# Taking turns between two PSUM banks for the two halves of a product

### What is the reference?

```python
x = x + jnp.concatenate([a_out, b_out], axis=-1) @ w_out          # output projection
s = jnp.einsum('bhld,bmhd->bhlm', q, mem_k) * X_HEAD_DIM ** -0.5
p = jax.nn.softmax(s, axis=-1)
o = jnp.einsum('bhlm,bmhd->blhd', p, mem_v).reshape(b, l, D_MODEL)
x = x + o @ w_o                                                   # attention's second product
...
a = jax.nn.silu(hg) * hu * gates[..., None]
y = jnp.einsum('tef,efd->td', a, w_down)                          # experts' down products
```

### What does the change do?

A new helper makes both halves at once: for each 128-row step it issues high by high for half 0 and half 1, then high by rest for both, then rest by high for both. Both banks are thus open at the same time, and the signals for the two halves come from the last two matmuls. The waits for free banks and for weights that stood ahead of the second half now stand ahead of both.

```diff
@@ front_stage, pe_program
         def out(s):
             pe.wait_ge(aT_ok, s + 1)
-            for h in range(2):
-                if h == 0 and s >= 1:
-                    pe.wait_ge(x1_ok, 2 * s - 1)
-                if s == 0:
-                    pe.wait_ge(rlo_ok, 4 * (5 + h))
-                hi, lo = PLACE[4 + h][1:]
-                last = split_product(pe, ps[:, 7 if h == 0 else 5, :],
-                                     [((cTh[:, c, :], cTl[:, c, :]), (hi[:, c, :], lo[:, c, :])) for c in range(KC)])
-                last.then_inc(out_ps, 1)
+            if s >= 1:
+                pe.wait_ge(x1_ok, 2 * s - 1)
+            else:
+                pe.wait_ge(rlo_ok, 4 * 6)
+            (h0, l0), (h1, l1) = (PLACE[4 + h][1:] for h in range(2))
+            split_halves(pe, (ps[:, 7, :], ps[:, 5, :]), out_ps,
+                         [((cTh[:, c, :], cTl[:, c, :]), ((h0[:, c, :], l0[:, c, :]), (h1[:, c, :], l1[:, c, :])))
+                          for c in range(KC)])
@@ attention_stage, pe_program
-        def out(t, n):
+        def out(t):
             pe.wait_ge(pT_ok, t + 1)
-            if t:
-                pe.wait_ge(x2_ok, 2 * t + n)
-            elif n == 0:
-                pe.wait_ge(x2_ok, 1)
-            split_product(pe, ps[:, 6 + n, :], [((pTh[:, j, :], pTl[:, j, :]), (VWh[j][:, n * 512:(n + 1) * 512],
-                                                                               VWl[j][:, n * 512:(n + 1) * 512]))
-                                                for j in range(KC)]).then_inc(out_ps, 1)
+            pe.wait_ge(x2_ok, 2 * t + 1)
+            half = lambda w, n: w[:, n * 512:(n + 1) * 512]
+            split_halves(pe, (ps[:, 6, :], ps[:, 7, :]), out_ps,
+                         [((pTh[:, j, :], pTl[:, j, :]), [(half(VWh[j], n), half(VWl[j], n)) for n in range(2)])
+                          for j in range(KC)])
...
+def split_halves(pe, outs, done, pairs):
+
+    for n, ((xh, xl), halves) in enumerate(pairs):
+        first, end = n == 0, n == len(pairs) - 1
+        for out, (wh, wl) in zip(outs, halves):
+            pe.matmul(out, xh, wh, start=first, stop=False)
+        for out, (wh, wl) in zip(outs, halves):
+            pe.matmul(out, xh, wl, start=False, stop=False)
+        for out, (wh, wl) in zip(outs, halves):
+            last = pe.matmul(out, xl, wh, start=False, stop=end)
+            if end:
+                last.then_inc(done, 1)
@@ experts_stage, pe_program
         def down(like, n, off, ready, free):
             pe.wait_ge(aT_ok, ready)
             pe.wait_ge(lo_ok[2], n)
-            for h in range(2):
-                if like >= 1:
-                    pe.wait_ge(y_ok, free[h])
-                split_product(pe, ps[:, 4 + h, :],
-                              [((aTh[:, c, :], aTl[:, c, :]), weights(2, off, c * D + h * 512))
-                               for c in range(FC)]).then_inc(dn_ps, 1)
+            if like >= 1:
+                pe.wait_ge(y_ok, free[1])
+            split_halves(pe, (ps[:, 4, :], ps[:, 5, :]), dn_ps,
+                         [((aTh[:, c, :], aTl[:, c, :]), [weights(2, off, c * D + h * 512) for h in range(2)])
+                          for c in range(FC)])
```

More of the change, by code:

```diff
@@ L1185, in pe_program @@
                 turn_scaled(pe, 0)
-            for n in range(2):
-                out(t, n)
+            out(t)
     return ((sp_early, sp_program), pool_program, (act_early, act_program), (dve_early, dve_program), (pe_early, pe_program))
```

### What does the profiler show before the change?

How to read it: one execution, slowest core, us unless ns; L and a number is a source line. 1 busy time by engine, 2 the same in 40 slices (tenths; PEclk the granted TensorE clock), 3 DMA queues, 4 the chain that set the end, 5 groups by cost and what they waited for, 6 DMA issues and landing times.

```text
span 984.5 us, 13630 instructions
## 1 busy us (share of the span) xinstructions
PE 914.6 (93%) x4762; PEld 741.7 (75%) x4762; DVE 455.8 (46%) x582; ACT 355.4 (36%) x521; POOL 235.5 (24%) x245
## 2 busy tenths in 40 slices
PE   6998999999999999989899999994699989999995
PEld 5787888888888867646688888873587877788874
DVE  5665221122212113432323332346968797877884
ACT  6854121112111112312322221345236575565652
POOL 0011000000000100000000110120335576877784
PEclk8999999999999999999999999996799999999998
DMA  9983001100110696662000003494368879786722
GB/s 379 379 299 118 22 33 43 43 22 23 43 43 7 238 404 283 271 242 104 4 1 0 1 14 149 163 346 155 92 201 332 332 263 348 247 305 226 268 65 89
DMA packets 42315, 162.34 MB, mean 165 GB/s; under 512 B 11945, under 2 KB 16425, under 8 KB 31736
## 3 DMA queue, kind: packets, MB, share of 16 engines
q1 hardware_dynamic: 25728, 129.32, 35.2%
q0 software_dynamic: 15216, 27.33, 8.0%
q10 hardware_dynamic: 1296, 4.72, 1.2%
HBM read 144.51 MB, written 44.71 MB: 192 GB/s over the span
## 4 chain that ended last, share of the span: by engine, by line
PE 71%; DVE 8%; DMA 8%; issue 5%; ACT 4%; POOL 2%; DVEq 1%; ACTq 1%; SPq 0%; POOLq 0%
PE ps L1637 12%; PE ps L1639 12%; PE ps L1638 12%; PE ps L565 5%; PE ps L567 5%; PE ps L566 5%; DMA acc_rows<-x,idxr 3%; PE ps L1052 3%; DMA t_ring<-in_vc 2%; ACT Wh L1805 2%; DMA x<-acc_rows,idx 2%; DVE Wl L1862 2%; PE ps L548 2%; PE ps L549 2%; PE ps L550 2%
## 5 line engine op out<-in xcount | busy, mean ns | idle before, releaser
L1862 DVE TENSOR_TENSOR Wl<-raw,Wh x45 | 102.8, 2295 | 40.4 <-ACT Wh L1805 40.4
L1805 ACT CAST Wh<-raw x45 | 85.4, 1910 | 14.1 <-issue 11.8
L1637 PE MATMUL ps<-Wh,e_xTh 128*128 (+1 forms) x216 | 87.7, 406 | 1.2 <-DVE e_xTl L1867 1.2
L565 PE MATMUL ps<-f_win_h,f_hTh 128*128 128x512 f32 x216 | 85.9, 398 | 0.6 <-DVE f_hTl L457 0.6
L1638 PE MATMUL ps<-Wl,e_xTh 128*128 (+1 forms) x216 | 85.1, 394 | 0.0
L1639 PE MATMUL ps<-Wh,e_xTl 128*128 (+1 forms) x216 | 84.9, 393 | 0.0
L567 PE MATMUL ps<-f_win_l,f_hTh 128*128 128x512 f32 x216 | 84.3, 390 | 0.0
L566 PE MATMUL ps<-f_win_h,f_hTl 128*128 128x512 f32 x216 | 84.1, 389 | 0.0
L274 POOL TENSOR_SCALAR f_st<-f_st 128x1 f32<-128x1 f32 x20 | 4.3, 217 | 269.9 <-ACT f_junk L354 223.2
L1723 POOL DMA_INDIRECT xg<-h_rows,idx x28 | 45.3, 1620 | 50.6 <-DVE idx L1582 29.2
L1637 PE MATMUL ps<-f_rg_h,f_cTh 128*128 128x512 f32 x144 | 56.7, 394 | 0.0
(11 more groups left out here) (318 smaller groups left out, 2012.4 us busy)
## 6 DMA issues: line engine op xcount, KB each, us to landing
raw<-in_w_e SPq DMA_DIRECT2D x48, 1024.0 KB, 6.9
t_ring<-in_kc SPq DMA_DIRECT2D x8, 1024.0 KB, 12.7
t_ring<-in_vc SPq DMA_DIRECT2D x8, 1024.0 KB, 8.5
f_win_raw<-in_w_in SPq DMA_DIRECT2D x3, 2048.0 KB, 22.7
f_xin<-in_x SPq DMA_DIRECT2D x9, 512.0 KB, 3.6
x_rows<-f_xin SPq DMA_DIRECT2D x9, 512.0 KB, 2.6
acc_rows<-x SPq DMA_DIRECT2D x9, 512.0 KB, 6.0
f_rg_raw<-in_w_out SPq DMA_DIRECT2D x2, 2048.0 KB, 10.1
```

The costliest lines, as they stand in the source:

```text
L565: pe.matmul(ps[:, bank, :], hTh[:, c, :], win_h[i][:, c, :], start=(c == 0), stop=False)
L1637: pe.matmul(out, xh, wh, start=(n == 0), stop=False)
L1805: act.copy(Wh[q][:, ds(off, PIECE)], raw[q][:, ds(off, PIECE)]).then_inc(hi_ok[q], 1)
L1862: dve.tensor_tensor(Wl[q][:, ds(off, PIECE)], raw[q][:, ds(off, PIECE)], Wh[q][:, ds(off, PIECE)].bitcast(F32), ALU.subtract).then_inc(lo_ ...
```

### How fast was the old version?

| | us |
|---|---|
| median of 3 runs | 993.13 |
| lowest and highest run | 988.38, 993.29 |
| span of the profiled execution (its own time is not listed apart) | 984.5 |
| TensorE busy | 914.6 (93%) |
| TensorE weight loads, overlapping | 741.7 (75%) |
| VectorE busy | 455.8 (46%) |
| ScalarE busy | 355.4 (36%) |

### Faster or slower?

Run time went up by 0.51%.

The change made the kernel slightly slower: 994.67 us median (989.27 to 999.94, 20 runs) against 988.83 us (985.66 to 993.77, 20 runs). The ratio is 1.0051, 95% interval 1.0033 to 1.0069, so some 5 us, 3.3 to 6.8; the medians lie 5.8 us apart.

A forecast was written before the change was run, and what follows sets the result against it. The prediction took TensorE to bound the kernel wherever the change acts. With no gain from the turns and three losses of 0.5 us, 993.1 + 1.5 gave some 994.5 us, range 987 to 1,000.

The forecast's parts named there:

- The turns bring TensorE no gain: All 1,140 swapped matmuls: same step of 0.22 to 0.23 us in the new order; rounding leaves at most 11 us otherwise.
- The ordinary projection tile hides the later addition, the first full tile doesn't: Output projection: both additions end near 253.0, before the bank is needed at 253.41; after the sample tile, 0.5 us lost.
- The hand-over to the attention's folds loses 0.5 us: Between projection and attention: the cover is too short for the later addition, costing 0.5 us.
- The last tile of the kernel loses 0.5 us: Kernel's end: half 0's addition (0.69 us) joins the one addition behind the last product, costing 0.5 us.
- Three places and no more: Cover too short only at the sample tile's successor, the hand-over to the folds and the kernel's last tile: 1.5 us.
- The other expert tiles change little: Expert stage outside the last tile: additions wait for TensorE only 2.6 us in all, so little changes.
- The slowdown of 18.5 us: Later addition holds up each of 27 expert tiles, 0.685 us each, giving 1,012 us; slower by over 0.5% had chance 0.18.

### Why was the prediction right about the time, but not about the loss?

The prediction was 994.5 us, a loss of 1.5 us, most likely within 0.5%. The time came out at 994.67 us, but by luck: the kernel before, taken as 993.13 us from three runs, has a median of 988.83 us over twenty, and the loss is some 5 us (ratio 1.0051, interval 1.0033 to 1.0069), more than three times the forecast. That is just on the far side of 0.5%, where the prediction had put a chance of 0.18; the interval reaches to both sides.

The main cause is that the half that used to end early now ends with the other, so that both of VectorE's additions stand behind a tile's last product. This is shown both ways. With the old order of products and nothing changed but that VectorE hears of half 0 only together with half 1, the kernel took 995.17 us against 989.95 (ratio 1.0049, interval 1.0030 to 1.0068). With the turns kept but half 0 three products ahead, so that its last product starts 0.93 us before half 1's and its addition of 0.69 us is hidden again, it took 988.46 us (0.9978, interval 0.9956 to 1.0000). Neither the turns nor the moved waits for free banks can be the cause, since the first of these kernels has neither and loses, and the second has both and doesn't.

Point by point:

- *The turns bring TensorE no gain.* Right: the step is 0.227 us from product to product in either order. The prediction had read it from one change of bank in the trace of the kernel before.
- *The ordinary projection tile hides the later addition, the first full tile doesn't.* Right: no wait in the ordinary tiles, where sixteen short products of TensorE cover the two additions; 0.35 us in the first full one, which has eight; 0.5 us forecast.
- *The hand-over to the attention's folds loses 0.5 us.* Right in kind: TensorE's wait there, for the last addition of the projection, rose from 0.34 to 0.71 us.
- *The last tile of the kernel loses 0.5 us.* Too small: from the last turned activation to the end it is 16.7 us instead of 15.5. The addition that the prediction saw behind the last product cost 0.7 us (12.0 instead of 11.3 us from the end of that product to the end of the span). It did not see that the two additions of the tile before also start later and delay the next operand on VectorE, for which TensorE waited 1.33 us instead of 0.92.
- *Three places and no more.* This is the step that failed. The last tile of the attention was left out: VectorE has two scalings of other rows between that tile's two additions, the first addition and the first scaling slid behind the last product, and over ScalarE's program order TensorE's wait for a router operand grew from 0.97 to 1.61 us; the stage, from the last turned probability to the last router product, took 31.1 us instead of 30.4.
- *The other expert tiles change little.* Right: with turns in the down products alone the kernel is at 1.0001 of the time before (interval 0.9979 to 1.0022), the longer end included. The slowdown of 18.5 us named as the strongest way, one late addition that holds up each of the 27 expert tiles, did not happen: VectorE's waits for TensorE ahead of the 54 additions rose only from 2.6 to 7.9 us in all.

What the traces show at these places adds up to 0.35 us in the first full tile, 0.3 at the hand-over (21.7 instead of 21.4 us from the last mixing product to the first fold), 0.7 in the last attention tile and 1.2 at the end: 2.6 us, about half of the loss. The other half goes with the granted clock: 0.9697 in the mean of the 20 runs of the change and 0.9703 with the old order and the late signal, 0.9729 in 35 runs of the kernel before and 0.9740 with half 0 ahead. Runs of the change at 0.977 and 0.965 differ by 8 us, which makes 0.003 of clock worth some 2 us. A straight line through the runs of each kernel, 150 runs in all, gives 0.72 us for 0.001; by this estimate the change at equal clock is still 2.2 us slower than the 35 runs of the kernel before, near these 2.6 us. The prediction had no term for the clock.

That the kernels whose half 0 comes late to VectorE in both the projection and the attention ran at a lower mean clock is measured; how the one brings the other is open. With the late signal in the projection alone (1.0013, interval 0.9990 to 1.0035) or in the attention alone (1.0017, interval 0.9998 to 1.0036) no clear drop of the clock was seen. And in the trace of the change the clock was at 0.50 (1.2 GHz) from 481.0 to 487.6 us, from inside a wait of TensorE of 3.41 us that is just as long in the kernel before, where the clock stayed at 1.00 (2.4 GHz).

The Trainium skill, Perfetto Trace Analysis, section Matmuls, says: "Independent matmul groups should rotate through different PSUM banks so the ACT/DVE evacuation of one overlaps the next group's matmuls". This case's trace agrees: in the last tile of the kernel before, half 0's addition runs from 972.11 to 972.79 us, ahead of half 1's last product at 972.82. It also shows the limit of it: the kernel before did rotate, group after group; taking turns inside two groups uses the same banks but ends both groups together, and the additions of 0.69 us lose their cover at the ends of stages.

### What carries over to other kernels?

When two results are built in turns, one product of each after the other, ask when the first one is finished, not only what a product costs: the work behind it loses its cover, and that shows at the ends of stages, where nothing else is left to run. If turns are wanted, let one result run ahead by as many products as its follow-up work lasts: three products were enough here for an addition of 0.69 us. For a difference of half a per cent, compare lengths of single stages over several traces and the times of many runs; the spans of two traces alone gave 13.4 us here for a loss of some 5.

### What did the runs show of the hardware?

At a granted clock of 1.00 the step of these 512-column products is 0.227 us, whether the neighbour goes to the same bank or to another one. At 0.50 it is 0.43 us (10 steps from 482.99 to 487.25 us in the trace of the change).

The granted clock of one and the same kernel on one core varies from run to run: over 35 runs of the kernel before, times went from 983.75 us (clock 0.979) to 995.19 us (0.968). That is a spread of 1.2%, larger than the effect studied.
